# Sample tokens of layer 1 on the prompt's weight chunks, caches in two stretches, new placement tables

## The chip, the cores and the metric

The kernel runs on one core of a Trainium2 chip. The metric is the device time of one execution in microseconds (us), the median over the runs shown; lower is better.

## The reference

One inference step of a two-layer decoder trunk, all in float32, for two groups of tokens: a prompt of 256 tokens (two tiles of 128, called A and B in the kernel) and eight sample tokens, one for each of eight sequences (called S).

- Layer 0 mixes tokens with latent attention. The prompt attends to itself. Each sample token attends to 2048 cached positions of its sequence: 16 pages of 128 rows, a latent of 128 and a rope key of 32 for each row.
- Layer 1 mixes with a gated MLP: `z = gelu(h @ w_in + b_in)` with `w_in` 1024 x 3072, halves `u` and `v`, `v` normed, mixed over 128 positions with causal 128x128 matrices, `(u * s) @ w_out` with `w_out` 1536 x 1024. A sample token opens a new chunk, so its mixing is a scale and a shift.
- After each mixer comes a PEER channel mixer: a query `h @ w_q` (1024 x 2048), 8 heads, for each head the best 16 of 128 x 128 experts by product keys, and then for each token 128 experts: the dot product of `h` with a row of `u_tab` (1024 values), gelu times gate, and the sum of rows of `v_tab` (1024 values) by these weights.
- Before each mixer stands an RMS norm with shift and scale, and behind it a gate, from `silu(c) @ w_mod` (1024 x 6144 for each layer).

The outputs are the two groups' activations, the new cache rows, and the normed `v` rows.

## The kernel before

**Expert slots.** The PEER mixer is cut into 34 steps, a list `STEPS` (L98): `(n, h)` is head h of block n, with n = 0, 1 for tiles A and B in layer 0, and 3, 4 in layer 1; `(2, None)` and `(5, None)` are the sample tokens' steps of layer 0 and layer 1. A prompt step has 16 slots, a sample step 8 (128 rows are 8 tokens x 16 experts), 528 slots in all. For each slot GpSimd issues two indirect DMAs (L813): one gathers 128 rows of `u_tab` (a *U gather*, 512 KB) into a ring of 7 buffers `uring`, the other 128 rows of `v_tab` (a *V gather*, 512 KB) into `vring`. VectorE takes the dot product of each `uring` buffer with the tile (L2046). When a step's 16 dots are there, ScalarE and VectorE make the weights (`gelu`, `tanh`, `weights`), ScalarE turns each weight into a diagonal block (L1566), and TensorE multiplies it with the `vring` buffer into `yacc` (eight matmuls of 64x512, L1274). A buffer is free for the next gather when VectorE (U) or TensorE (V) is done with it.

**Weights.** All other weights come in 183 *chunks* of 768 KB to 1 MB through the SyncE queue (`load_chunk`, L696) into a ring of 4 buffers, `wring`; at the start the empty expert rings hold chunks too. A chunk is loaded when TensorE is done with the chunk four places before it.

**Order.** `schedule()` (L234) returns one list of stages, and every engine runs through it in this order. Each engine's program calls `spot()` after most of its instructions or small groups of them. The spots of an engine are numbered in program order, and a table for each engine (`PLAN_PE`, `PLAN_ACT`, `PLAN_DVE`, `PLAN_SP`) says at which spot which units of expert work or chunk loads stand: `U` a dot, `P` a gelu, `W` the weights of a step (on SyncE, `W` is a chunk load), `V` the matmuls of a slot, `D` a diagonal, `T` a tanh, `Y` the copy of a finished `yacc`, and `N` a small matmul with zeros into `yacc` (`keep_clock`, L1277). `PLAN_POOL` is the order of the gathers (`U`, `V`) and of the cache gathers (`K`, `C`). Nothing of this is decided at run time: an engine waits at each unit until its semaphores allow it, and everything behind it in the engine's order waits too.

**The stages around the change**, in order:

1. Until tile A's first two heads are routed there is no expert work. Then the rest of layer 0 for A and for B runs (with `mod` chunks between), the sample tokens' `mla_in` and `cache_init`, and `cache` 0 and 1: `cache b` is the attention of sample token b over its 2048 cached positions.
2. `peer_out 0` (adds A's expert sum), the gated MLP of tile A (`sgu_v` x8, `sgu_vnorm`, `sgu_u` x8, `sgu_mix`, `sgu_out`), the norm, A's query and routing in layer 1 with `cache` 2 to 4 between the routings.
3. `peer_out 1`, the same for tile B, with `cache` 5 to 7 between the routings.
4. `cache_out`, the output projection of the sample tokens, their norm, `query_s 2` (8 chunks of 1 MB), `topk_s 2`. The routing of a sample step goes out to DRAM and comes back in another layout through 16 small DMAs on SyncE; the U gathers of that step wait for `route_in`. Then `peer_out 3` and `peer_out 2`.
5. Layer 1 of the sample tokens: norm, 16 stages `sgu_s` (each loads again a 768 KB chunk of `sg_w_in`, and runs four matmuls of 32 columns on it), `sgu_s_mix`, `sgu_out 2` (6 chunks of `sg_w_out` again), norm, `query_s 5` (8 chunks of `peer_w_q` again), `topk_s 5`, `peer_out 4`, `peer_out 5`.

In stage group 5 the sample tokens use the very weights that tile B used in group 3, and load them a second time: 16 x 768 KB and 14 x 1 MB.

Of the kernel before, what the change touches and what calls it, by code (L numbers as in the profile page):

```python
# [18 lines left out]
ALU = mybir.AluOpType  # L19
# [6 lines left out]
NT = 8  # L26
# [92 lines left out]
410:VNV 411:V 423:V 425:V 428:V 441:V 442:V 452:V 460:V 461:V 467:VV 478:V 484:V 496:V 500:VVV 512:V 515:V 521:VV
524:V 525:V 528:V 546:V 549:VV 551:VV 561:NV 563:VVVV 566:V 567:V 569:VV 570:VVVVNVVV 571:V 572:VVVV 573:V 574:VV  # L120
583:V 589:VVVV 590:VV 591:VVV 597:V 598:V 599:V 621:V 623:V 624:VVNV 629:VN 630:VV 631:VV 632:V 646:VVV 647:VV
648:VVVV 649:VV 650:V 654:V 658:V 661:VVVV 663:VNVV 666:VVV 667:VVVVVV 668:VV 669:V 678:VV 684:VVVVVVV 686:V 693:V
696:V 697:VVV 698:V 699:VV 701:V 718:V 737:V 755:V 777:V 778:V 781:V 782:V 784:V 804:V 805:V 806:V 807:VVV 811:V 830:N
831:V 832:VVV 835:VVVVV 837:V 841:NVVV 843:VVVV 844:VNVVVVVNVV 845:V 846:V 847:V 852:V 861:VVVV 862:VV 863:V 864:NVV
866:N 872:V 875:V 884:V 888:N 896:N 899:VV 900:VV 902:V 903:NV 908:VVV 910:V 912:V 917:V 919:VVVV 920:VNVV 922:V 923:V
931:V 932:VVN 933:VV 934:VVVVVVVVVV 937:V 938:VVV 939:VVV 941:VNVVV 942:V 946:V 949:V 956:VVNN 957:VVVNV 959:VV
962:VVV 967:VV 975:V 978:V 980:V 998:VV 999:V 1004:V 1007:VVVVVVVV 1008:V 1010:VVNV 1011:VV 1012:V 1013:VV
1014:VVVVNVVVVV 1016:VV 1021:NVV 1023:VV 1026:VV 1033:VV 1037:V 1041:V 1045:VN 1046:N 1048:VVVVV 1051:VV 1052:VVVV
1053:N 1054:NV 1057:V 1060:V 1066:V 1067:V 1070:V 1071:VV 1072:VN 1075:V 1077:VV 1087:NVVV 1088:VV 1090:VVV 1091:VVV
1095:VV 1096:V 1098:VV 1100:V 1101:V 1104:VV 1106:V 1108:N 1110:V 1112:VVN 1113:VV 1114:VV 1115:VVVV 1116:VVVVVVVV  # L130
1117:VVNVV 1118:VVVNNVVVVVVVVVVVV 1119:NVVVV 1121:VVV 1122:V 1123:VVVNN
"""
PLAN_ACT = """
111:T 116:DDDDD 121:D 123:D 131:DDD 132:D 136:DDD 138:D 143:D 146:T 147:DDD 148:D 149:DD 150:DD 154:DDD 158:DD 159:DD
162:DT 165:D 166:D 167:D 168:D 172:D 173:D 181:D 184:D 188:T 189:D 190:DDD 192:DDDDD 194:DDD 195:D 197:D 198:D 199:DT
203:DDD 204:D 205:DDD 211:D 213:DD 216:DDD 220:DD 222:DTD 224:D 227:DDDD 228:D 229:DD 230:D 233:DD 234:DD 237:DDD
# [89 lines left out]
CACHE0 = [sum(CACHES[:i]) for i in range(4)]  # L226


def rope_before(b):

    return b not in CACHE0
# [1900 lines left out]
```

## Time and profile before

| | |
|---|---|
| median of 3 runs | 2020.93 us (2004.1 to 2021.28) |
| profiled execution, first to last instruction | 2136.8 us |
| busy: TensorE, VectorE, GpSimd, ScalarE | 72%, 62%, 55%, 17% |
| mean share in which the DMA engines were busy, 40 slices | 6 to 9 tenths or more in each, 9 in most |
| bytes moved, mean rate | 751.57 MB, 352 GB/s |
| granted TensorE clock, mean | 0.814 |

The profiled execution is 5.7% longer than the median of the runs. All durations below are of the profiled execution. A stretch of time was given to a stage by following the program's order along VectorE's and ScalarE's instructions, line by line.

### The profile page before, as it was taken

The page shows a single profiled execution, that of the slowest core. Times are in us where ns is not written, and L with a number is a line of the kernel's source. Part 1 is how long each engine was busy: PE and PEld are TensorE (multiplying, and loading weights), DVE is VectorE, ACT ScalarE, POOL GpSimd, SP SyncE. Part 2 cuts the span into 40 slices and gives each one's busy share as a digit, 9 for nine tenths or more (in the row PEclk, how much of TensorE's full clock was granted, in tenths as well). Part 3 has the DMA queues.
Part 4 walks back from the last instruction along what each step waited for, and adds up shares of the span by engine and source line. Part 5 has one row for each costly group of instructions (what it writes and reads, how often), then busy time and mean ns, then how long its engine had stood idle before and what let it go on. Part 6 is the DMA issues. An engine that isn't in the chain of part 4 may idle for free.

```text
span 2136.8 us, 25746 instructions
## 1 busy us (share of the span) xinstructions
PE 1549.0 (72%) x9280; PEld 752.4 (35%) x9280; DVE 1321.9 (62%) x3189; ACT 353.4 (17%) x934; POOL 1185.7 (55%) x1097
## 2 busy tenths in 40 slices
PE   5863767867579799878785999897877741563765
PEld 2453233522135346524442456534423310111211
DVE  2369886887776555488676756587885336434442
ACT  0210121111122111112131211131312110010011
POOL 0023665566776645467646645577675257744655
PEclk8887878987687897988887897997988785777777
DMA  9868989999999999999969799999998989999998
GB/s 371 314 236 346 365 330 347 391 396 382 347 346 348 359 404 373 361 414 347 382 212 345 271 375 401 378 345 349 367 337 303 352 309 343 402 417 370 377 349 306
DMA packets 213941, 751.57 MB, mean 352 GB/s; under 512 B 27236, under 2 KB 35628, under 8 KB 213816
## 3 DMA queue, kind: packets, MB, share of 16 engines
q0 software_dynamic: 155136, 564.20, 69.8%
q1 hardware_dynamic: 58680, 185.72, 22.4%
q8 instruction: 75, 1.23, 0.2%
q14 instruction: 50, 0.41, 0.0%
HBM read 747.74 MB, written 2.10 MB: 351 GB/s over the span
## 4 chain that ended last, share of the span: by engine, by line
PE 43%; DVE 14%; DMA 13%; issue 12%; POOL 8%; another core or an unknown queue 7%; ACT 2%; SPq 1%; DVEq 0%; POOLq 0%; ACTq 0%
PE yacc L1274 13%; DMA vring<-in_peer_v,expert 6%; POOL uring L813 4%; PE pp L1062 4%; DVE uring L2046 4%; POOL vring L813 3%; PE pp L1036 3%; PE pp L1125 3%; PE pq L1125 2%; PE ps L1160 2%; PE ps L870 2%; PE pp L1197 1%; DMA uring<-in_peer_u,expert 1%; PE ps L1184 1%
## 5 line engine op out<-in xcount | busy, mean ns | idle before, releaser
L813 POOL DMA_INDIRECT uring<-in_peer_u,expert x512 | 571.5, 1116 | 471.1 <-DVE dots L2046 191.1
L1274 PE MATMUL yacc<-vring,diag 64*64 64x512 f32 x4096 | 659.3, 727 | 230.1 <-DMA vring<-in_peer_v,expert 118.0
L813 POOL DMA_INDIRECT vring<-in_peer_v,expert x512 | 542.2, 1059 | 430.6 <-PE yacc L1274 263.3
L2046 DVE CUSTOM_DVE_ANT_0 uring<-uring,h 128x1024 f32<-128x1024 f32 x512 | 614.9, 1226 | 201.2 <-DMA uring<-in_peer_u,expert 175.7
L1274 PEld LDWEIGHTS yacc<-vring,diag 64*64 64x64 f32 x4096 | 158.0, 154 | 589.1 <-issue 345.5
L1566 ACT ACTIVATE diag<-cst,wts 128x64 f32<-128x64 f32 (+1 forms) x528 | 155.4, 338 | 470.4 <-PE yacc L1274 229.9
L1062 PE MATMUL pp<-hT,wring 128*128 128x128 f32 x1024 | 128.9, 287 | 10.4 <-DMA wring<-in_peer_w_q 4.6
L1062 PEld LDWEIGHTS pp<-hT,wring 128*128 128x128 f32 x1024 | 124.1, 202 | 28.1 <-issue 26.2
L1929 DVE TENSOR_REDUCE arena<-arena 128x16 f32<-128x1024 f32 x64 | 77.8, 1216 | 63.8 <-ACT arena L1505 58.8
L1317 ACT ACTIVATE arena<-ps 128x512 f32<-128x512 f32 (+6 forms) x77 | 39.9, 532 | 253.4 <-remote 76.9
L1125 PE MATMUL pp<-w_uk,arena 128*128 128x512 f32 x128 | 75.3, 677 | 3.4 <-issue 2.7
L1126 PEld LDWEIGHTS ps<-qabs,arena 128*128 128x128 f32 x256 | 50.5, 197 | 65.1 <-issue 65.1
L1125 PE MATMUL pq<-w_uk,arena 128*128 128x512 f32 x128 | 70.2, 636 | 0.5 <-issue 0.5
L870 PE MATMUL ps<-cst,arena 128*128 128x128 f32 (+2 forms) x101 | 19.7, 335 | 63.2 <-DMA out_new_v_s<-arena 22.0
L1831 DVE MAX8 t<-sc 128x8 f32<-128x128 f32 (+1 forms) x68 | 20.0, 294 | 65.5 <-ACT sc L1317 62.9
L1036 PE MATMUL pp<-wring,arena 128*128 128x512 f32 x136 | 59.6, 594 | 0.0
L1046 PE MATMUL ps<-wring,hTs 128*32 128x256 f32 (+1 forms) x384 | 37.1, 500 | 22.1 <-DMA wring<-in_sg_w_in 9.9
L2046 DVE CUSTOM_DVE_ANT_0 uring<-uring,h_rep 128x1024 f32<-128x1024 f32 x16 | 19.6, 1225 | 53.1 <-DMA uring<-in_peer_u,expert_s 53.1
L1804 DVE TENSOR_TENSOR h<-h,pp 128x1024 f32<-128x1024 f32 x8 | 9.8, 1220 | 67.5 <-PE pp L1036 50.8
L870 PE MATMUL ps<-cst,h 128*128 128x128 f32 x72 | 15.1, 337 | 50.3 <-DVE h L1686 42.6
L1160 PEld LDWEIGHTS ps<-arena,kv 128*128 128x128 f32 x256 | 43.5, 266 | 4.1 <-issue 4.0
L1160 PE MATMUL ps<-arena,kv 128*128 128x8 f32 x256 | 44.1, 312 | 0.0
(306 smaller groups left out, 1823.0 us busy)
## 6 DMA issues: line engine op xcount, KB each, us to landing
wring<-in_peer_w_q SPq DMA_DIRECT2D x48, 1024.0 KB
wring<-in_sg_w_in SPq DMA_DIRECT2D x48, 768.0 KB
wring<-in_w_mod SPq DMA_DIRECT2D x35, 1024.0 KB
wring<-in_sg_w_out SPq DMA_DIRECT2D x18, 1024.0 KB
uring<-in_w_mod SPq DMA_DIRECT2D x9, 1024.0 KB, 12.7
wring<-in_mla_w_o SPq DMA_DIRECT2D x9, 1024.0 KB
uring<-in_peer_u,expert POOLq DMA_INDIRECT x512
vring<-in_peer_v,expert POOLq DMA_INDIRECT x512
```

The lines of the kernel that those rows point to most:

```text
L813: pool.indirect_dma_start(ring[:, slot % RING, :], None, table[n // 3], bass.IndirectOffsetOnAxis(ap=idx, axis=0)).then_inc(land[slot % RI ...
L870: last = pe.transpose(out[0:a.shape[-1], r * i:r * i + r], a, ident[0:r, 0:r])
L1036: last = pe.matmul(pp[:, q], lhs[:, P * g:P * g + P], w[:, c, 512 * q:512 * q + 512], start=g == 0, stop=g == 2 * n - 1)
L1062: last = pe.matmul(pp[:, j // 4, P * (j % 4):P * (j % 4) + P], w[:, c, P * j:P * j + P], hT[:, kk, :], start=kk == 0 and j % 4 == 0, stop= ...
L1125: pe.matmul(kn_bank[j % 2][:, i], lhs, w_uk[:, :], start=True, stop=True)
L1126: last = pe.matmul(ps[0][:, H * tile:H * tile + H], lhs, qabs[:, b, :], start=False, stop=True, skip_group_check=True)
L1160: pe.matmul(ps[1][:, 264:272], kv[:, i, :], pr[:, H * i:H * i + H], start=i == 0, stop=False)
L1274: last = pe.matmul(yacc[64 * q:64 * q + 64, r], diag[at, slot % RING, :], v[at, 512 * q:512 * q + 512], start=first, stop=final)
L1317: return act.activation(out, in_, ACT.Copy)
L1566: act.activation(diag[:, slot % RING, 0:base.shape[-1]], base, ACT.Copy, scale=wts[:, p % 2, slot - SLOT0[p]:slot - SLOT0[p] + 1]).then_in ...
L1929: signal(dve.tensor_reduce(ssn[:, 16 * j:16 * j + 16], knsq[:, 1024 * (j % 2):1024 * (j % 2) + 1024].rearrange("p (i d) -> p i d", d=NOPE) ...
L2046: dve.tensor_tensor_reduce(u, u, rows_h[:, :], 1.0, 0.0, ALU.mult, ALU.add, dots[:, p % 2, i:i + 1]).then_inc(u_used, 1)
```

## The change

- **Shared chunks.** `sgu_v B` and `sgu_u B` also run the sample tokens' matmuls (`sample_unit`, four of 32x384 for each chunk) on the chunk that tile B has in `wring`; `sgu_out 1` also makes the sample tokens' output projection, into `pq`; the two `query` stages of block 4 also make the sample tokens' query, into `pq`. The stages `sgu_s` (16), `sgu_out 2` and `query_s 5` are gone, with their 30 chunk loads; a short stage `score_s` does the key scores that stood at the end of `query_s`. 153 chunks are left.
- **Buffers.** The sample tokens' `u`, `v` and scratch lie in the cache tile `kv`, and the gain rows in `kr`; four small loads of the gain move from `sgu_s_mix` to `sgu_v B`, and TensorE's wait there for the store of the sample `v` rows (`v_out`, 80) is gone.
- **Order.** For the sample tokens to be in layer 1 when tile B is, all of their layer 0 comes first. Caches 0 to 2 stand before `peer_out 0`, and caches 3 to 7 between tile A's routings in layer 1; `cache_out` to `topk_s 2` follow them. `peer_out 2` and the sample norm stand before `sgu_v B`. `(2, None)` moves from behind 26 prompt steps to behind 20, `(5, None)` from behind 32 to behind 28. `peer_out 3`, `4` and `5` stand last.
- **Tables.** All five tables are new. `PLAN_PE` has no `N` any more (48 before). At the start SyncE issues 10 chunk loads before the first tile of x, 3 before.

Slots whose dot (U) and matmuls (V) the tables have placed by the end of a stage, of 528, counted in the tables:

| end of stage | U, V before | U, V after |
|---|---|---|
| `cache_init` | 126, 106 | 110, 101 |
| last stage before `peer_out 0` | 170, 135 (2 caches) | 165, 147 (3 caches) |
| last `mod` chunk of layer 1 | 220, 171 | 201, 183 |
| last cache of tile A's routings | 296, 262 (caches 2-4) | 309, 289 (caches 3-7) |
| `topk_s 2` | 426, 405 | 320, 310 |
| norm of the sample tokens for layer 1 | 443, 424 | 336, 328 |
| last norm of layer 1 | 499, 471 | 380, 356 |
| `topk_s 5` | 517, 517 | 417, 405 |

```diff
 def expert_steps():
     a0, b0, a1, b1 = ([(n, h) for h in range(PH)] for n in (0, 1, 3, 4))
-    return a0 + b0 + a1 + b1[:2] + [(2, None)] + b1[2:8] + [(5, None)] + b1[8:]
+    return a0 + b0 + a1[:4] + [(2, None)] + a1[4:] + b1[:4] + [(5, None)] + b1[4:]
...
-CACHES = (2, 3, 3)
+CACHES = (3, 5)
...
-    sgu = lambda t: ([("norm", t, 1, 0)] + [("sgu_v", t, c) for c in range(KD)] + ...
+    sgu = lambda t, *mixed: ([("sgu_v", t, c) for c in range(KD)] + [("sgu_vnorm", t)] + [("sgu_u", t, c) for c in range(KD)] +
+                             [("sgu_mix", t), *mixed, ("sgu_out", t), ("norm", t, 1, 1)])
...
+    era1 = ([("peer_out", 0), ("sgu_init",), ("norm", A, 1, 0)] + sgu(A) +
+            heads(3, (4, 4))[:1] + mods(1, 20, 24) + woven(heads(3, (4, 4))[1:], caches[CACHE0[1]:]) +
+            [("cache_out",), ("proj", S), ("norm", S, 0, 1), ("query_s", 2), ("topk_s", 2)])
+    era2 = ([("peer_out", 1), ("norm", B, 1, 0), ("peer_out", 2), ("norm", S, 1, 0)] + sgu(B, ("sgu_s_mix",)) + [("norm", S, 1, 1)] +
+            heads(4, (4, 4)) + [("score_s", 5), ("topk_s", 5)])
+    return start + era0 + era1 + era2 + [("peer_out", 3), ("peer_out", 4), ("peer_out", 5)]
...
@@ projection
+                            if tile == B and n == 6:
+                                last = quad_matmuls(pq[:, 0], gT_s[:, 32 * g:32 * g + 32], w[:, c, :], QUAD, g == 0, g == 2 * n - 1)
@@ query
+                        if n == 4:
+                            last = quad_matmuls(pq[:, 0], hTs[:, kk, :], w[:, c, :], QUAD, kk == 0, kk == KD - 1)
@@ sgu_v (sgu_u alike, into ps[1])
+                if tile == B:
+                    last = sample_unit(pp[:, 0], w, c, 0)
                 signal(last, "v")
+            def sample_unit(out, w, c, at):
+                last = quad_matmuls(out, hTs[:, c, :], w[:, 0, :], SGQ, c == 0, False)
+                if c == KD - 1:
+                    last = quad_matmuls(out, ones[at:at + 1, 0:32], rows[at:at + 1, :], SGQ, False, True)
+                return last
@@ sgu_s_mix
                 point(k, 1)
-                pe.wait_ge(v_out, 80)
                 after(pe, DVE, k, "gated")
@@ load_mod_bias
+                if row == 0:
+                    sp.wait_ge(cleared, 5)
@@ value_sum
-                    pe.wait_ge(mod_done[DVE], rows_before(FIRST_QUERY))
+                    pe.wait_ge(mod_done[DVE], rows_before(FIRST_QUERY) if h == 0 else len(MODS) // MOD_ROW)
@@ PLAN_PE, its last entries
+1004:V 1013:V 1014:VVVVVVVVV 1015:VVVVVVVVVVV 1032:VVVVVVVVVVVVVVVVVVVVV 1034:VV 1038:VVV 1039:VVV 1040:VVV
+1041:(114 V in one spot)
```

## Rows read from the trace of the kernel before

**Rows 1.** The page: busy us, share of the span, instructions, by engine.

```profile
PE 1549.0 (72%) x9280; PEld 752.4 (35%) x9280; DVE 1321.9 (62%) x3189; ACT 353.4 (17%) x934; POOL 1185.7 (55%) x1097
```

**Rows 2.** The page's DMA totals; two queues: packets, MB, share of 16 engines.

```profile
DMA packets 213941, 751.57 MB, mean 352 GB/s; under 512 B 27236, under 2 KB 35628, under 8 KB 213816
...
q0 software_dynamic: 155136, 564.20, 69.8%
q1 hardware_dynamic: 58680, 185.72, 22.4%
```

**Rows 3.** DMA issues: tensor, queue, times issued, KB each.

```profile
wring<-in_peer_w_q SPq DMA_DIRECT2D x48, 1024.0 KB
wring<-in_sg_w_in SPq DMA_DIRECT2D x48, 768.0 KB
```

**Rows 4.** Windows, whole span: busy us (instructions) by engine, PE clock, DMA share, GB/s.

```profile
0.00:585.00 585.00, 392.14 (x2471) 205.38 (x2471) 405.50 (x1119) 84.89 (x247) 268.66 (x249) 0.81 0.90 348
585.00:725.00 140.00, 106.86 (x594) 55.03 (x598) 92.01 (x177) 33.74 (x68) 95.23 (x87) 0.78 0.94 342
725.00:914.00 189.00, 172.06 (x977) 100.24 (x970) 97.05 (x179) 25.59 (x61) 96.94 (x85) 0.88 0.97 382
914.00:1220.00 306.00, 233.91 (x1299) 114.36 (x1303) 228.41 (x570) 66.40 (x156) 188.91 (x180) 0.82 0.87 327
1220.00:1356.00 136.00, 128.41 (x610) 72.65 (x602) 76.31 (x141) 18.21 (x43) 65.19 (x59) 0.89 0.99 383
1356.00:1668.00 312.00, 257.45 (x1544) 127.33 (x1545) 229.06 (x572) 73.08 (x179) 208.79 (x193) 0.88 0.93 345
1668.00:1725.00 57.00, 40.12 (x364) 16.04 (x364) 22.59 (x73) 8.94 (x35) 16.01 (x18) 0.79 0.95 347
1725.00:1810.00 85.00, 23.66 (x174) 8.51 (x170) 39.12 (x80) 4.75 (x17) 55.02 (x51) 0.63 0.89 321
1810.00:2065.00 255.00, 151.23 (x987) 41.08 (x985) 113.70 (x246) 28.51 (x100) 151.21 (x143) 0.73 0.99 387
2065.00:2137.00 72.00, 43.14 (x280) 11.76 (x280) 18.14 (x35) 9.32 (x30) 39.78 (x39) 0.81 0.87 311
```

**Rows 5.** The same window, of L1274 alone and of L1062 alone: PE busy, PEld busy.

```profile
914.00:1220.00 306.00, 119.90 (x736) 30.28 (x740) 0.82 0.87 327
...
914.00:1220.00 306.00, 15.31 (x128) 14.67 (x128) 0.82 0.87 327
```

**Rows 6.** Windows with fewer or more chunk loads beside the gathers, columns as in rows 4.

```profile
1810.00:1820.00 10.00, 0.60 (x2) 0.00 (x0) 6.40 (x11) 0.00 (x0) 7.84 (x8) 0.50 0.99 374
1880.00:1890.00 10.00, 6.05 (x48) 1.09 (x40) 1.23 (x2) 1.39 (x4) 7.17 (x7) 0.89 1.03 421
1912.00:1966.00 54.00, 18.82 (x151) 6.32 (x151) 32.48 (x72) 3.96 (x13) 27.35 (x24) 0.66 0.97 371
2100.00:2110.00 10.00, 5.80 (x32) 1.09 (x32) 3.70 (x7) 0.00 (x0) 7.86 (x8) 0.68 0.98 371
```

**Rows 7.** The page's two groups of gathers: busy us, mean ns | idle before, releaser.

```profile
L813 POOL DMA_INDIRECT uring<-in_peer_u,expert x512 | 571.5, 1116 | 471.1 <-DVE dots L2046 191.1
...
L813 POOL DMA_INDIRECT vring<-in_peer_v,expert x512 | 542.2, 1059 | 430.6 <-PE yacc L1274 263.3
```

**Rows 8.** Waits, all engines: us in total, times, longest us.

```profile
POOL uring L813 <- issue: 145.5, 469, 1.4
...
PE ps L870 <- DMA out_new_v_s<-arena: 22.0, 1, 22.0
...
POOL uring L813 <- DMA gate_s<-route_g: 14.2, 2, 7.8
```

**Rows 9.** The chain that ended last: start us, us, what; near the end.

```profile
2125.23 6.79 DMA vring<-in_peer_v,expert_s
```

**Rows 10.** VectorE L1854, 1370 to 1410: three routings' experts; first and last start.

```profile
L1854 DVE SCALAR_TENSOR_TENSOR expert<-ef x3: 174/175/176, 1385.1 to 1407.0; 128x16 uint32<-128x16 f32 x3
```

**Rows 11.** VectorE's timeline, end of tile B's norm: start us, us, instruction.

```profile
1232.50 0.69 DVE L1686 TENSOR_TENSOR h<-h,ps 128x512 f32<-128x512 f32 x1
```

More of the change, by code:

```diff
@@ L119 @@
[L119 to L123, printed above, removed]
@@ L224 @@
 MOD_ROW = 4
-CACHES = (2, 3, 3)
-CACHE0 = [sum(CACHES[:i]) for i in range(4)]
+CACHES = (3, 5)
+CACHE0 = [sum(CACHES[:i]) for i in range(3)]
 def rope_before(b):
@@ L345, in labels @@
         return [f"w{i}" for i in range(8)] + ["qT", "s"], [], ["q0", "q1", "qT", "s"]
+    if kind == "score_s":
+        return ["qT", "s"], [], ["qT", "s"]
     if kind == "topk_s":
@@ L362, in labels @@
     if kind == "sgu_out":
-        return ["row"] * (tile != S) + [f"w{i}" for i in range(6)], ["x"], ["row"] * (tile != S)
+        return ["row"] + [f"w{i}" for i in range(6)], ["x"] + ["xs"] * (tile == B), ["row"]
     if kind == "peer_out":
@@ L578, in begin @@
             else:
-                if not (kind in ("sgu_v", "sgu_u", "sgu_s") and SCHEDULE[j][0] == kind):
+                if not (kind in ("sgu_v", "sgu_u") and SCHEDULE[j][0] == kind):
                     j += 1
@@ L686, in chunk_source @@
                     return rows_of(t["peer_w_q"][s[1] // 3][:, D * f:D * f + D], c, 256)
-                if s[0] == "sgu_s":
-                    f, c = s[1] // 8, s[1] % 8
-                    return rows_of(t["sg_w_in"][0][:, SGH * f:SGH * f + SGH], c, P)
                 f = {"sgu_v": 1, "sgu_u": 0}[s[0]]
@@ L739, in _ @@
                     sp.dma_start(su, bcast(t["sg_g_v"], P)).then_inc(gv_in, 16)
+                    for q in range(4 * (tile == B)):
+                        sp.dma_start(gv_s[32 * q:32 * q + NT, :], bcast(t["sg_g_v"][:, SGQ * q:SGQ * q + SGQ], NT)).then_inc(gv_in, 16)
                 spot()
@@ L1052, in sgu_out @@
             def sgu_out(k, tile):
-                projection(k, tile, gT_s if tile == S else su, 6)
+                projection(k, tile, su, 6)
             def query(k, n, h, g):
@@ L1204, in sgu_u @@
                                          ones[32:33, :], start=False, stop=True, skip_group_check=True)
+                if tile == B:
+                    last = sample_unit(ps[1], w, c, 32)
                 signal(last, "u")
@@ L1526, in sgu_v @@
                         last = copy(sv[:, 512 * q:512 * q + 512], (ps[0], ps[1], pq[:, 0])[q][:, :])
+                    if tile == B:
+                        last = copy(sv_s, pp[:, 0, 0:SGQ])
                     signal(last, "v")
@@ L1541, in sgu_u @@
                         last = copy(su[:, 512 * q:512 * q + 512], (pp[:, 0], pp[:, 1], ps[0])[q][:, :])
+                    if tile == B:
+                        last = copy(su_s, ps[1][:, 0:SGQ])
                     signal(last, "u")
-            def sgu_s(k, j):
-                begin(act, k)
-                if j % 8 == 7:
-                    after(act, PE, k, "z")
-                    signal(copy(sv_s if j // 8 else su_s, ps[j // 8][:, 0:SGQ]), "z")
             def sgu_s_mix(k):
@@ L1587, in _ @@
                           cache=cache, sgu_v=sgu_v, sgu_vnorm=sgu_vnorm, sgu_u=sgu_u, sgu_mix=sgu_vnorm,
-                          sgu_s=sgu_s, sgu_s_mix=sgu_s_mix, proj=projection, sgu_out=projection, peer_out=peer_out,
+                          score_s=score_s, sgu_s_mix=sgu_s_mix, proj=projection, sgu_out=projection, peer_out=peer_out,
                           tables=tables)
@@ L1795, in attn_alone, with residual @@
                 point(k, 1)
-            def residual(k, tile, acc):
+            def residual(k, tile, acc, name="x"):
                 h = h_tok[tile][:, :]
@@ L1819, in sgu_out @@
                 residual(k, tile, pp)
+                if tile == B:
+                    residual(k, S, pq, "xs")
             def peer_out(k, n):
```

171 lines of the change are left out of this document (70 added, 101 removed), and 2 rows, old and new, of the table FLOW.

## The prediction, as put on record before the changed kernel ran

> **What bounds it now.** I read the page's totals first: no engine is over 72% busy [rows 1], while 751.57 MB pass in 2136.8 us, 352 GB/s [rows 2]. The two queues' packets fill 69.8% and 22.4% of the 16 DMA engines' time, 92% together: the DMA engines come closest to being full, and every other resource has slack on average. Then the windows by stretch [rows 4]: the reader should see that the DMA share is 0.94 or more in most, and lowest in four: the start, the cache stretch 914 to 1220 (0.87), the return of the sample routing at 1725 (0.89), and the end (0.87). In the cache stretch TensorE is busy 234 of 306 us, VectorE 228: there it is the order on the engines that holds the gathers back. Last, short windows [rows 6]: with gathers alone (at 1810 and 2100) 371 to 374 GB/s pass and GpSimd is busy 7.8 of 10 us; with chunk loads beside them (1880) 421. A gather costs GpSimd about 1.09 us [rows 7] and 0.31 us of issue (145.5/469) [rows 8], 1.40 us for 524,288 bytes: 374 GB/s. So a stretch of gathers alone goes at GpSimd's pace, and chunks ride beside it at no cost up to 421.
>
> **What goes.** 30 chunk loads: 16 of `sg_w_in` at 768 KB, and 8 of `peer_w_q` and 6 of `sg_w_out` at 1024 KB [rows 3], 12.58 + 14.68 = 27.3 MB. Priced at the queue's own packet time (185.72 MB in 22.4% of 2136.8 = 479 us) that is 70 us of full DMA engines; at the mean rate 78 us. This is what the change can win in bytes. On TensorE nothing goes but weight waits: the sample matmuls are moved, not removed. TensorE's wait of 22.0 us for the store of the sample v rows [rows 8] goes too, as do the 48 filler matmuls, which lie in gaps.
>
> **What comes back.** The bytes are saved only if the DMA engines are as full as before, and the new order decides that. I count the slots between two stages from the tables (given with the change) and price each stretch by the slowest of: bytes, TensorE, VectorE with its chains. A gather is 0.524 MB, a pair 1.05.
>
> 1. To `cache_init`: before 585 us, 232 units; after 211. 21 gathers fewer are 11 MB, 31 us at 352 GB/s: 554. But the routings of tile B now stand almost alone (by the tables 35 units from B's first query on, where 76 stood), and VectorE's chain of 11 us for each (three experts' rows from 1385.1 to 1407.0) [rows 10] sets the pace there. From above, 591 (nothing won). I take 580, nearer to that end, since VectorE is busy 405 of 585 us already [rows 4].
> 2. Caches 0 to 2 with 8 `mod` chunks: before, two caches in 140 us. After, 101 gathers and 8 MB, 61 MB: 173 us at 352; TensorE: 107 of 140 us before, one more cache (33 us, below) and 16 more V, about 160. Bounds 173 and 200 (a third cache at 60). I take 185.
> 3. Tile A's MLP and query: TensorE 172 of 189 us, and 29 + 7 V instead of 36: 188.
> 4. Five caches, eight routings and one query. TensorE: of 233.9 us before, 119.9 are 92 slots (736 matmuls by 8), 1.30 each, and 15.3 the query [rows 5]; 98.7 us are left for three caches, 33 each. After: 5 x 33 + 15 + 106 x 1.30 = 318 us. Bytes: 214 gathers and 4 MB, 116 MB, 331 us. Before, TensorE filled 76% of this stretch and 83% of the next cache stretch (257 of 312) [rows 4]. Bounds 331 (bytes) and 318/0.76 = 418; at 0.86, between the bytes and what has been seen, 370. I take that.
> 5. `cache_out` to `topk_s 2`: 57 us before; 32 gathers and 12 MB, some prefetched: 60.
> 6. The sample routing's return, its 8 gathers, dots, weights, `peer_out 2`, norm. Before 85 us (1725 to 1810) with 51 gathers beside; now MLP B waits for it on all engines, with 16 U and 18 V beside, and U gathers are blocked on GpSimd for about 7 us by the return (14.2 for two) [rows 8]. 55 to 85, taken 70.
> 7. MLP B: 136 us before less the norm (1220 to 1233) [rows 11], plus some 10 us of sample matmuls (an estimate: TensorE's 18.8 us from 1912 to 1966 less ten slots at 1.30 leave 6 for the sample output projection), `sgu_s_mix` (at most 54 us before, output projection and a 22.0 us wait in it [rows 6, 8], so now 20 to 30) and a sample norm (12, as B's): 168. Bytes: 72 gathers and 19 MB, 162 us. Both agree.
> 8. Block 4: two queries (16 each) [rows 5], eight routings (12 each with a dot), scores and `topk_s 5` (20, two routings' worth): 148. The V clumps there (24 and 23) lie beside VectorE's routings on other engines.
> 9. The tail has no stages: 111 U and 123 V are left, about 14 of them in the rings, 220 x 1.40 = 308, and 12 for the last slots and `peer_out` [rows 9]: 320. Before, the last 327 us ran at 387 and 311 GB/s [rows 4], so the tail is no slower than what it replaces; it only has no chunks to carry.
>
> The small edits cost nothing that I can see: SyncE's 10 chunks ahead of x put x at about 11 MB (29 us at 387), when the first norm still waits for its `mod` rows at 31; the four small gain loads and the extra copies lie under MLP B's VectorE chain.
>
> Sum: 580 + 185 + 188 + 370 + 60 + 70 + 168 + 148 + 320 = 2089 us, 48 less than 2136.8, a factor of 0.978. On the median of the runs, 2020.93, that is **1975 us**.
>
> The DMA engines would then carry 724 MB in 2089 us, 347 GB/s: the saving of 70 to 78 us, of which 22 to 30 are given back, mostly in points 1, 4 and 6. The Trainium skill, "DMA: Bandwidth & Descriptors", section "Issuing engines are not separate DMA queues", says that DMAs from all engines run on the same 16 DMA engines, and that a second issuing engine saves only the sequencer's time. By that rule the tail would run at the 421 GB/s of rows 6, 274 + 12 = 286 us, and the whole at 2055, 1943 on the runs, which is inside rival (a); this case's rows of gathers alone say 374, and that pace is in the sum.
>
> **Rivals.**
>
> (a) *The bytes decide alone.* The tables keep the DMA engines as full as before. 724.3 MB at 352 GB/s are 2058 us; at the 381 GB/s that the packets' own time gives (751.57 MB in 92.2%), with 130 us of idle for the start and the ends, 2031. Times 0.946: 1921 to 1946 us. For it: 92% is a high share, and the wait for the store is gone. Against: five caches and the sample chain stand where the share was lowest. Chance 0.25.
>
> (b) *The order gives it all back.* Stretches 1 and 4 to 7 each at the middle of their upper halves: 591, 395, 62, 78, 172: 2139 us with the rest, 2110 to 2158 on the profile. 1996 to 2041 us, no change. Chance 0.17.
>
> (c) *Slower: the cache stretch is bound by TensorE.* Its place is between the last `mod` chunk and `topk_s 2`, where 5 x 33 us of cache matmuls and 106 slots stand in one line on TensorE while the chunk ring is idle. At the 76% of before it takes 418 us (+48 to the sum); with it stretch 2 at 200 (+15), stretch 6 at 85 (+15), and stretch 1 at 591 (+11): 2178, 2060 us. It decides from about 0.78 of TensorE's busy share downwards. For it: both cache stretches had 76% and 83%; the tables have clumps (21 V in one spot near the end of the stages), and a clump that waits for gathers holds the stage behind it. Where TensorE was busy 0.6 of 10 us, its clock stood at 0.50, the 1.2 GHz level [rows 6], and no filler matmuls are left. "TensorE: Matmul & The Clock Gate", section "What's actually happening" (the Trainium skill) says that the throttled state is the default and activity releases it; the trace agrees, and by that rule a TensorE that waits in small gaps through the cache stretch would pay (c)'s price. Against: the stretch has less VectorE work per slot, and more gathers between caches fill the rings. Chance 0.20.
>
> That the chunks aren't saved is excluded by the diff: 153 loads stand in the list.
>
> **Numbers.** Forecast 1975 (1955 to 1996): 0.38. Range: from (a)'s 1921, lowered a little, to 2062, which takes in most of (c): 1915 to 2062; outside lie the ends of (a) and (c), 2 in 10. One per cent is about what a measurement can tell here (the runs shown differ by 0.9%): faster than 2000.7 is the forecast and (a), 0.63; within 1% 0.17; slower 0.20.
>
> **What would show it.** Queue q1 at about 158 MB and `sg_w_in` x32, `peer_w_q` x40. The last 300 us with gathers alone at 370 to 380 GB/s, GpSimd busy 0.78, TensorE and VectorE under half. The cache stretch with five caches in 350 to 390 us at about 315 GB/s. A dip in the DMA share between `topk_s 2` and `sgu_v B`. Wrong if the tail runs at 400 or more (then a faster time), or if the cache stretch takes over 400 us.

## The result, and the profile after

The changed kernel takes 2048.8 us (median of 4 runs, 2039.5 to 2052.7), the kernel before 2019.8 in the same session: a ratio of 1.0151, 95% interval 1.0102 to 1.0201. It is 1.5% slower; the forecast was 2.3% faster, so the prediction was wrong. The profiled execution of before that it rested on (2136.8 us) was slower than any of the timed runs, and a second profile of the same kernel, run 1 below, spans 2024.7.

The bytes went as forecast. These are the page's DMA totals, queues and chunk issues of the kernel after (columns as in [rows 2, 3]):

```profile
DMA packets 207827, 724.28 MB, mean 355 GB/s; under 512 B 26756, under 2 KB 35148, under 8 KB 207704
...
q0 software_dynamic: 155136, 564.20, 73.0%
q1 hardware_dynamic: 52568, 158.46, 20.1%
...
wring<-in_peer_w_q SPq DMA_DIRECT2D x40, 1024.0 KB, 11.8
...
wring<-in_sg_w_in SPq DMA_DIRECT2D x32, 768.0 KB, 7.3
```

27.3 MB are gone, and q1's packet time fell from 479 to 410 us. But the share of both queues together is 93.1% of 2037.7 us: some 140 us in which the DMA engines have nothing to move. The second profile of before has this:

```profile
DMA packets 213941, 751.57 MB, mean 371 GB/s; under 512 B 27236, under 2 KB 35628, under 8 KB 213816
...
q0 software_dynamic: 155136, 564.20, 72.2%
q1 hardware_dynamic: 58680, 185.72, 23.6%
```

95.8% of 2024.7, so 85 us idle. The change takes 43 us of packet time away and puts 55 us of idle in its place. By the packets' times in the two traces, before is idle for 56 us up to 713 and for 25 from there to its end. After is idle for 49 us up to 725, and then for 25 in the cache stretch (895 to 1260), 37 from 1331 to 1714 and 21 in the tail. (These sums are some 5 us lower, since here two small queues count as work too.)

Windows of the kernel after by the nine stretches of the prediction (columns as in [rows 4]):

```profile
0.00:538.00 538.00, 349.63 (x2373) 191.93 (x2373) 386.52 (x1083) 85.78 (x236) 238.64 (x224) 0.83 0.92 355
538.00:725.00 187.00, 158.88 (x947) 82.56 (x948) 127.46 (x246) 55.34 (x109) 132.64 (x122) 0.83 0.97 363
725.00:895.00 170.00, 162.00 (x942) 96.64 (x944) 78.90 (x148) 25.92 (x58) 89.87 (x78) 0.91 0.99 387
895.00:1260.00 365.00, 290.33 (x1651) 150.22 (x1651) 305.11 (x716) 99.38 (x208) 252.97 (x229) 0.82 0.93 344
1260.00:1331.00 71.00, 47.23 (x436) 17.97 (x432) 27.80 (x83) 10.58 (x37) 29.46 (x30) 0.81 0.98 379
1331.00:1391.00 60.00, 29.27 (x149) 13.79 (x150) 32.52 (x76) 6.05 (x17) 37.31 (x34) 0.64 0.83 298
1391.00:1558.00 167.00, 155.37 (x871) 74.27 (x875) 94.39 (x190) 23.29 (x57) 89.48 (x75) 0.88 0.93 365
1558.00:1714.00 156.00, 108.32 (x852) 52.41 (x844) 126.74 (x393) 25.47 (x81) 99.64 (x91) 0.83 0.90 329
1714.00:2038.00 324.00, 152.34 (x992) 41.67 (x992) 144.95 (x261) 41.64 (x131) 229.87 (x218) 0.72 0.93 361
```

And the second profile of before, by the stretches of [rows 4]:

```profile
0.00:578.00 578.00, 382.45 (x2455) 201.24 (x2459) 402.20 (x1114) 84.24 (x247) 265.97 (x245) 0.82 0.91 351
578.00:713.00 135.00, 109.11 (x626) 54.73 (x622) 94.83 (x182) 33.63 (x68) 101.52 (x91) 0.79 0.96 364
713.00:893.00 180.00, 168.05 (x969) 98.28 (x958) 97.32 (x180) 25.60 (x61) 100.42 (x84) 0.91 1.00 397
893.00:1153.00 260.00, 213.34 (x1279) 104.94 (x1281) 223.25 (x562) 66.50 (x156) 187.84 (x175) 0.86 0.98 375
1153.00:1280.00 127.00, 125.39 (x615) 71.48 (x607) 80.97 (x150) 17.30 (x40) 64.65 (x60) 0.91 1.02 410
1280.00:1570.00 290.00, 251.78 (x1550) 127.05 (x1551) 229.56 (x571) 74.50 (x180) 212.97 (x197) 0.88 0.99 384
...
1703.00:1954.00 251.00, 148.33 (x985) 39.88 (x989) 114.02 (x247) 28.48 (x101) 157.02 (x143) 0.71 1.00 392
1954.00:2024.00 70.00, 42.77 (x288) 11.77 (x280) 18.13 (x35) 9.37 (x30) 39.66 (x39) 0.82 0.87 320
```

The reader should see two things. First, against [rows 4] the largest part of the first profile's surplus, 46 of 112 us, lies in 914 to 1220 (306 us at a DMA share of 0.87; here 260 at 0.98), and little in the start (585; 578). The hole in the cache stretch on which the prediction built was not there in the second. Second, before holds the DMA engines at 0.98 to 1.02 from 713 to 1570, while after has 0.83 to 0.93 in four of its five stretches from 895 to 1714.

The times at which GpSimd starts its n-th expert gather, with the chunk loads into `wring` and the cache gathers (`K` and `C`) issued by then, are worked out from the two traces and show where the time goes:

```
            before, second profile           after
gather    us    chunks  cache gathers     us    chunks  cache gathers
  384     861     85        12            867     86        16
  608    1242    113        22           1256     97        32
  800    1553    127        32           1654    135        32
  992    1912    165        32           1928    135        32
```

At gather 384 the two kernels are nearly level. At 608 after is 14 us behind, although it has loaded 16 chunks of 768 KB less (12.6 MB, 32 us at before's 392 GB/s); it has 10 cache gathers more (3.3 MB, 8 us). With the bytes at that price the new order has cost some 38 us by there. Then the sample chain, MLP B and block 4 stand in one piece: from 608 to 800 after takes 398 us, before 311. The difference in chunks and cache gathers is 17.7 MB, 45 us; the other 42 of the 87 us are again the order's. From there on after has only gathers, and by gather 992 it has won back 85 of the 101 us.

### The profile page after: what moved, and what is told of

The parts are those of the page before. It is cut to its first block and busy times, and to the rows that moved or that the text cites. A ratio compares the mean times of both kernels' runs of the same rounds, so it can differ in the third digit from the quotient of the medians.

```text
span 2037.7 us, 25438 instructions
## 1 busy us (share of the span) xinstructions
PE 1453.4 (71%) x9198; PEld 721.5 (35%) x9198; DVE 1324.4 (65%) x3189; ACT 373.4 (18%) x934; POOL 1199.9 (59%) x1097
## 5 line engine op out<-in xcount | busy, mean ns | idle before, releaser
L1257 PE MATMUL yacc<-vring,diag 64*64 64x512 f32 x4096 | 603.8, 714 | 306.4 <-ACT diag L1556 186.8
L786 POOL DMA_INDIRECT vring<-in_peer_v,expert x512 | 555.0, 1084 | 336.3 <-PE yacc L1257 202.7
L1257 PEld LDWEIGHTS yacc<-vring,diag 64*64 64x64 f32 x4096 | 153.7, 153 | 659.6 <-issue 390.9
L1556 ACT ACTIVATE diag<-cst,wts 128x64 f32<-128x64 f32 (+1 forms) x528 | 164.0, 342 | 507.3 <-PE yacc L1257 459.8
L1794 DVE TENSOR_TENSOR h<-h,pp 128x1024 f32<-128x1024 f32 x8 | 9.8, 1220 | 87.3 <-ACT h L1300 40.3
L1562 ACT ACTIVATE ew<-ew 128x16 f32<-128x16 f32 (+1 forms) x34 | 7.3, 214 | 313.5 <-DVE ew L1972 313.2
L1300 ACT ACTIVATE arena<-ps 128x512 f32<-128x512 f32 (+5 forms) x73 | 38.0, 536 | 99.7 <-PE ps L843 40.8
L1437 ACT ACTIVATE eg<-ctop,eg 128x16 f32<-128x16 f32 (+1 forms) x34 | 10.4, 305 | 230.9 <-DVE eg L1836 230.9
L906 PE MATMUL ps<-mrows,cst 128*128 128x256 f32 x128 | 37.5, 444 | 12.0 <-DVE top_s L1849 9.7
L2038 DVE DVE_READ_ACCUMULATOR2_ANT dots<- 128x1 f32 x528 | 42.9, 81 | 0.0
```

Of the source, the lines that this page charges most:

```text
L786: pool.indirect_dma_start(ring[:, slot % RING, :], None, table[n // 3], bass.IndirectOffsetOnAxis(ap=idx, axis=0)).then_inc(land[slot % RI ...
L906: last = pe.matmul(out[:, q // 2, 256 * (q % 2):256 * (q % 2) + 256], ident[:, one:one + 1].to_broadcast([P, P]), mrows[:, r, :], start=Tr ...
L1257: last = pe.matmul(yacc[64 * q:64 * q + 64, r], diag[at, slot % RING, :], v[at, 512 * q:512 * q + 512], start=first, stop=final)
L1300: return act.activation(out, in_, ACT.Copy)
L1556: act.activation(diag[:, slot % RING, 0:base.shape[-1]], base, ACT.Copy, scale=wts[:, p % 2, slot - SLOT0[p]:slot - SLOT0[p] + 1]).then_in ...
L2038: dve.tensor_tensor_reduce(u, u, rows_h[:, :], 1.0, 0.0, ALU.mult, ALU.add, dots[:, p % 2, i:i + 1]).then_inc(u_used, 1)
```

## The experiments

All ratios are to the kernel before, with 95% intervals; 0.01 is 20 us. The kernel after stands at 1.0151, with an interval of 10 us to each side. A difference between two edited kernels is that of their ratios, and is no surer than that.

**1. before_again**: the kernel before, profiled a second time, unchanged.

> The kernel before, unchanged, profiled once more. The profiled execution that the prediction's durations come from took 2136.8 us, the timed runs 2004 to 2021 us; the profiled execution of the changed kernel took 2037.7 us and its timed runs 2040 to 2053. Theory A (the profiled execution of before was slowed as a whole, and the factor 0.978 was taken from a stretched base): the new profiled execution takes about 2018 us, with each stretch shorter than in rows 4, above all those in which the DMA engines were full. Theory B (profiling costs this kernel 116 us and the changed one nothing): 2130 us or more again.

2026.5 us, span 2024.7. The 112 us of surplus belonged to one execution, so Theory B falls. Theory A had expected it above all where the DMA engines were full; the most lay where their share was lowest. What slowed that execution no run shows.

**2. before_small**: what the bytes alone are worth in the old order.

```diff
-sp.dma_start(home[:, 0:kk * w].rearrange("p (k n) -> p k n", k=kk), src).then_inc(land, 16)
+m = w // 16 if CHUNKS[n][0][0] == "sgu_s" or CHUNKS[n][0] in (("sgu_out", S), ("query_s", 5)) else w
+sp.dma_start(home[:, 0:kk * w].rearrange("p (k n) -> p k n", k=kk)[:, :, 0:m], src[:, :, 0:m]).then_inc(land, 16)
```

> The kernel before with the sample tokens' 30 second chunk loads of layer 1 cut to one sixteenth of their columns (25.6 MB of 27.3 MB not moved; the sample tokens' layer 1 computes with stale columns). Order and tables as before. Theory 1 (bytes are what bounds, wherever they are saved): 68 to 75 us less than before, about 1948 us. Theory 2 (the end of the kernel is paced by the gathers' issue on GpSimd and by the sample tokens' chain, and chunks ride beside): 0 to 20 us less, 2000 us or more.

1974.3 us, ratio 0.9757 (0.9683 to 0.9831): 49 us (34 to 64) for 25.6 MB, between the two theories, where the queue's own packet time says 66. So the prediction's term of 70 us was too large by some 20, and the new order costs not the 22 to 30 us that it gave back but about 80 (1.0151 less 0.9757, with some 18 to each side).

**3. after_dummy_tail**: chunk loads put back, into the tail of after, 26 of 1 MB that nobody reads.

> The changed kernel plus 26 chunk loads of 1 MB (27.3 MB, as many bytes as the change saves) that nobody reads, one about every 3.7 slots in the tail that has gathers alone. Theory 1 (the tail is bound by bytes): 27.3 MB at 374 to 388 GB/s, 70 to 73 us more than the changed kernel, 2120 us, ratio to before about 1.050. Theory 2 (the tail is paced by GpSimd's 1.40 us for each gather, and chunks ride beside up to 421 GB/s): (122 + 27) MB at 421 GB/s are 354 us where 320 stood, so up to 35 us more; if the pace of the gathers holds wholly, less than 10 us more, ratio 1.015 to 1.033.

2092.9 us, 1.0375 (1.0306 to 1.0443): 44 us more, between the 70 of Theory 1 and the 35 at most of Theory 2. Windows of its tail, and below them the second one in the kernel after:

```profile
1740.00:1800.00 60.00, 26.03 (x160) 6.71 (x160) 20.21 (x36) 5.83 (x19) 38.85 (x38) 0.67 1.01 404
1800.00:2000.00 200.00, 82.55 (x488) 19.61 (x488) 76.88 (x138) 18.16 (x60) 134.03 (x128) 0.66 1.03 420
```
```profile
1800.00:2000.00 200.00, 89.33 (x576) 22.70 (x576) 92.18 (x167) 23.17 (x77) 154.60 (x148) 0.68 1.00 389
```

With chunks beside the gathers 420 GB/s pass, without them 385 (1714 to 2000 of after, share 0.99). But the chunks don't ride at no cost: GpSimd issues 128 gathers in these 200 us, 148 without them. A MB of chunks is paid at 1.6 us here and 1.9 in before_small, where a full DMA engine takes 2.6. By the medians a quarter to two fifths of a chunk's bytes ride in what the gathers leave unused; by the intervals it is between almost nothing and three fifths.

**4. to 7. Which engine holds the cache stretch.** after_light_pe and before_light_pe narrow the key matmuls; after_light_dve and before_light_dve shorten the square sums.

```diff
-pe.matmul(kn_bank[j % 2][:, i], lhs, w_uk[:, :], start=True, stop=True)
+pe.matmul(kn_bank[j % 2][:, i, 0:128], lhs, w_uk[:, 0:128], start=True, stop=True)
```
```diff
-dve.tensor_reduce(ssn[...], knsq[...].rearrange("p (i d) -> p i d", d=NOPE), X, ALU.add)
+dve.tensor_reduce(ssn[...], knsq[...].rearrange("p (i d) -> p i d", d=NOPE)[:, :, 0:16], X, ALU.add)
```

> The kernel after, with one thing left out: the key matmuls of the eight caches (128x512, 16 for each cache) write 128 of their 512 columns, so scores are wrong. In the cache stretch (895 to 1260 us, five caches) these 80 matmuls are 46.3 + 44.2 = 90.5 us of TensorE's 290; about 65 us go, 105 in the whole kernel. Theory T (TensorE's line sets the stretch): it falls to what the bytes want, 344 x 365 / 387 = 325 us, so 30 to 40 us less in all, 2009 to 2019. Theory V (VectorE's line, busy 305 of 365 us there, sets it): less than 10 us, 2039 to 2049. Theory R (neither, the order of gathers in the rings does): less than 10 us too.

> The kernel after, with one thing left out: the square sums of the caches' keys (a reduction of 128x1024, 8 for each cache, 1.215 us each) take 16 of 64 values, so about 35 us of VectorE go in the cache stretch and 55 in the whole kernel. Theory V (VectorE's line sets the cache stretch): 20 to 35 us less, 2014 to 2029. Theories T and R: less than 10 us, 2039 to 2049.

> The same cut of the key matmuls in the kernel before, where three caches at a time stand between gathers and chunks and the DMA share of these stretches is 0.98 and 0.99: 0 to 10 us less under T (there the DMA engines are full already), nothing under V and R: 2010 to 2020.

> The same cut of the square sums in the kernel before: 0 to 10 us less under V, nothing under T and R: 2010 to 2020.

Measured: 1.0105 (1.0055 to 1.0156), 1.0173 (1.0119 to 1.0227), 0.9969 (0.9941 to 0.9997) and 1.0024 (0.9996 to 1.0053). At most 9 us less than the kernel without the cut (6 us in before_light_pe), which the intervals leave open. The cache stretch did not get shorter in either; first after_light_pe, then after_light_dve:

```profile
896.00:1263.00 367.00, 269.84 (x1651) 158.56 (x1655) 305.81 (x719) 97.46 (x208) 255.54 (x229) 0.71 0.93 345
```
```profile
892.00:1255.00 363.00, 290.37 (x1651) 150.22 (x1655) 274.68 (x717) 99.23 (x208) 251.53 (x226) 0.82 0.93 345
```

365, 367, 363 us, the same 344 to 345 GB/s, though VectorE has 30 us less. The cut on TensorE came out smaller than meant, 20 us of 65: the key matmuls fell by 41.5 us (90.5 to 49.0), and the others grew by 21, at a granted clock of 0.71 where it was 0.82. So TensorE's line is not wholly excluded by this run, VectorE's is. In the 365 us GpSimd works 253 and passes some 68 us between gathers (0.30 each for 229); that leaves about 44 us of real waits.

**8. after_light_sample**: the sample tokens' matmuls on tile B's chunks write 32 columns (by a copy of the helper, `narrow_matmuls`, for these calls alone).

```diff
-last = pe.matmul(out[32 * q:32 * q + 32, 0:n], lhs, w[:, n * q:n * q + n], start=first, stop=final)
+last = pe.matmul(out[32 * q:32 * q + 32, 0:32], lhs, w[:, n * q:n * q + 32], start=first, stop=final)
```

> The kernel after, with one thing left out: the sample tokens' matmuls on tile B's chunks (in the gated MLP, its output projection and the query of block 4) write 32 of their 384 or 256 columns, so their results are wrong. In MLP B (1391 to 1558), where TensorE is busy 155 of 167 us, they are 6.8 + 6.8 + 7.7 = 21.3 us; about 17 go, and about 8 in block 4. Theory P (TensorE sets MLP B, and the sample work on it is paid in full): 12 to 20 us less, 2029 to 2037. Theory R: TensorE has the gathers' matmuls to wait for anyway, under 6 us less.

2030.2 us, 1.0056 (1.0027 to 1.0085): 19 us less. Theory P. The matmuls in question in the kernel after (line, tiles, shapes, count | busy us, mean ns), 21.3 us in 1391 to 1558 and, in the last row, 10.2 in block 4's query:

```profile
L1021 PE MATMUL pq<-wring,kv 128*32 128x256 f32 x96 | 7.7, 391 | 0.0
L1021 PE MATMUL pp<-wring,hTs 128*32 128x384 f32 x64 | 6.8, 498 | 0.0
L1021 PE MATMUL ps<-wring,hTs 128*32 128x384 f32 x64 | 6.8, 498 | 0.0
L1021 PE MATMUL pq<-wring,hTs 128*32 128x256 f32 x128 | 10.2, 391 | 0.0
```

The cut takes about 14 us off the first three rows and 6 off the last (4.3 us are left of 10.2). From the first matmul of `sgu_v B` to the last of block 4's query the kernel after takes 218 us, and this one 202, so most of it is paid there. In before the same matmuls stood in a stretch where TensorE had time (busy 148.33 of 251 us, above), while on tile B's chunks it is busy 155 of 167 us. That they were nearly free in before is argued from this, not shown: the cut was not made there.

**9. after_no_return**: the sample gathers take other rows, known earlier, and wait for no routing.

```diff
-if i == 0 and h is None:
-    pool.wait_ge(route_in, ...)
-idx = expert_s[:, i:i + 1] if h is None else expert[n % 3][:, h, i:i + 1]
+idx = expert[n // 3][:, 3, i:i + 1] if h is None else expert[n % 3][:, h, i:i + 1]
```

> The kernel after, with one thing left out: the gathers of the two sample steps take the rows of head 3 of the tile before them in place of the sample tokens' own experts, so GpSimd does not wait for the sample routing to come back from DRAM (15.6 us at 1328, with no chunk loads beside it; VectorE's dots still wait for it). Theory R: 7 to 13 us less, 2036 to 2042, and a DMA share of 0.95 or more between topk_s 2 and the first sgu_v chunk, where it is 0.83. Rival (the stall only shifts work that fits in later): under 4 us.

2047.2 us, 1.0146 (1.0106 to 1.0186): nothing, as the rival had it, but for another reason. GpSimd's waits in 1325 to 1355 (engine, line, releaser: us in total, times, longest us), here:

```profile
POOL uring L784 <- DVE dots L2036: 15.4, 2, 14.0
```

and in the kernel after:

```profile
POOL uring L786 <- DMA gate_s<-route_g: 15.6, 1, 15.6
```

The dots still wait for the return, so after seven gathers GpSimd stands at the ring in place of the routing. The share in that stretch is 0.85, from 0.83. What the return costs when both waits go was not tried.

**10. to 12. The end, and the order of the gathers.** after_small_last puts (5, None) last and alternates U and V from gather 448 of each table on; after_alternate has the alternation alone; after_edf writes GpSimd's whole order anew from after_small_last's trace.

```diff
-return a0 + b0 + a1[:4] + [(2, None)] + a1[4:] + b1[:4] + [(5, None)] + b1[4:]
+return a0 + b0 + a1[:4] + [(2, None)] + a1[4:] + b1 + [(5, None)]
...
-PLAN_POOL (from U 448): UUVVVVVUUVVVUVVUVUUUUUUUUUVUUVUVUVUVVVVU...
+PLAN_POOL (from U 448): UVUVUVUVUVUVUVUVUVUVUVUVUVUVUVUVUVUVUVUV...
```

> The kernel after with the sample step of layer 1, (5, None), last in STEPS, so that a step of 8 slots ends the program as it did before, and from gather 448 of each table on U and V gathers in strict alternation; the last entries of the VectorE and ScalarE tables are written anew for it. Theory R (what costs is where gathers stall with no chunk load in the ring): after issues its last gather 20.6 us before the end, with a stall of 6.6 us, before 10.7 us before the end; 8 to 14 us less, 2034 to 2041. Rival (the end is set by GpSimd's pace alone and the last landings overlap): under 4 us.

> The kernel after with nothing changed but GpSimd's order: from U gather 448 on U and V in strict alternation (as in after_small_last, whose step order is not taken over). after_small_last was about 22 us faster than after. If the order of the gathers gave that: 2027 to 2033. If the short last step gave it: 2043 to 2049.

> after_small_last with GpSimd's order written anew for the whole program from its own trace: at each point the gather whose buffer is free, and of two the one whose consumer came to it first. 339 of 1072 places change. Theory R (gathers held behind another one whose buffer is not free cost the time): 10 to 25 us less than after_small_last, 2002 to 2017. Rival (the stages on TensorE and VectorE set the pace of the consumers, the order only follows): within 5 us of it, 2022 to 2032.

1.0042 (1.0015 to 1.0069), 1.0118 (1.0090 to 1.0146), 1.0055 (1.0034 to 1.0076). The two edits together give 22 us, more than expected. By the ratios the alternation gives 7 of them and the short last step 15. The profiles don't bear that division out. GpSimd's last gathers in the kernel after:

```profile
1999.16 0.93 POOL L786 DMA_INDIRECT vring<-in_peer_v,expert  x1 [0.31 <-issue]
2006.72 0.94 POOL L786 DMA_INDIRECT vring<-in_peer_v,expert  x1 [6.62 <-PE yacc L1257]
2008.42 0.94 POOL L786 DMA_INDIRECT vring<-in_peer_v,expert  x1 [0.77 <-PE yacc L1257]
```

the longest such stall among the last gathers of after_alternate, and two gathers of after_small_last, the second the first of its short last step:

```profile
1997.00 0.94 POOL L786 DMA_INDIRECT vring<-in_peer_v,expert  x1 [1.52 <-PE yacc L1257]
```
```profile
2003.30 0.94 POOL L786 DMA_INDIRECT vring<-in_peer_v,expert  x1 [0.30 <-issue]
2004.54 0.94 POOL L786 DMA_INDIRECT vring<-in_peer_v,expert_s  x1 [0.30 <-PE yacc L1257]
```

The stall of 6.62 us is gone with the short step, but with the alternation alone it is down to 1.52 already. The last 64 of GpSimd's 1088 indirect loads, to the end, take 109 us in after, 99 in after_alternate and 98 in after_small_last. From the last gather to the end it is 20.6, 18.9 and 19.0 us, where before has 10.7. So what the short last step gives by itself stays open, as does half of the 22 us. The order over the whole program (339 of 1072 places) gave nothing: the rival, the consumers set the pace and the order follows. Theory R, as an account of GpSimd's order, falls for this one other order.

**13. to 15. GpSimd's own pace.** after_slow_pool adds four met waits ahead of each of the last 222 gathers, after_memset and before_memset a clear of 128x32 values.

```diff
+if slot >= 417:
+    if spared_n[0]:
+        pool.wait_ge(spared, spared_n[0])
+    pool.memset(spare[:, :], 0.0).then_inc(spared, 1)
```

> The kernel after, where GpSimd executes four more waits, already met, ahead of each of the gathers of the last 111 slots (222 gathers). A gather there takes it 1.059 us and 0.31 us between two, 1.37 in all, and it waits for nothing. If the four waits take d us, theory G (GpSimd's pace sets the tail) expects 222 x d more: at 0.2 us 44 us more, 2093. Rival D (the DMA engines, at a share of 0.99, set it): less than a third of that, since GpSimd's longer gathers (19 of 209 over 1.6 us) would shrink instead.

> The kernel after, where GpSimd clears 128x32 values that nobody reads ahead of each gather of the last 111 slots (222 gathers), and waits for the clear before the next one. If a clear takes d us between two gathers, theory G (GpSimd's pace sets the tail) expects 222 x d more, at 0.2 us 44 us (2093); rival D (the DMA engines set it) less than a third.

> The same clears in the kernel before, where these gathers have chunk loads beside them and fill the DMA engines to 0.95 to 1.00. Theory G and D alike: less than a third of 222 x d, at 0.2 us under 15 us. If it is as much as in the kernel after, GpSimd's pace sets both tails, and the chunk loads ride for nothing in before.

1.0144 (1.0103 to 1.0185), 1.0219 (1.0186 to 1.0252), 1.0066 (1.0042 to 1.0090): nothing, 14 us, 13 us. Inconclusive, as the traces say why. In after_memset:

```profile
1851.95 0.14 POOL L792 MEMSET spare<- 128x32 f32 x1
1852.26 0.94 POOL L795 DMA_INDIRECT vring<-in_peer_v,expert_s  x1 [0.17 <-POOL spare L792]
1853.20 0.14 POOL L792 MEMSET spare<- 128x32 f32 x1
1853.51 0.94 POOL L795 DMA_INDIRECT vring<-in_peer_v,expert_s  x1 [0.17 <-POOL spare L792]
```

From gather to gather it is 1.25 us here, as without the clear: 0.14 + 0.17 take the place of the 0.30 that stood there. The four waits went into time that was free. The clear did so only in part: over 1714 to 2000 the mean from one gather to the next is 1.42 us with it and 1.37 without, which over 222 gathers is 10 of the 14 us. In before's tail the means are 1.76 and 1.77, yet its runs rose by 13 us. So the clears don't tell the two tails apart.

**16. and 17. Masked or additive?** after_two joins after_small_last and after_light_sample; after_all_light adds the cuts of 4, 5 and 9.

> after_small_last and after_light_sample together (the sample tokens' matmuls on tile B's chunks write 32 of 384 or 256 columns). If the two costs are separate: 22 + 19 us less than after, a ratio of 0.995 to before, 2004 to 2010. If the two cuts free the same slack: 2018 to 2027.

> after_two with the narrow key matmuls, the narrow square sums and the sample gathers that wait for no routing as well (these three alone gave 9, 0 and 1 us, in ratios). If the costs are separate and additive: 10 us below after_two, 1994 to 2000. If each stall was masked by another (theory M): 1965 to 1985, near before_small, whose chunk bytes are the same. If the rest is in the gathers and the DMA engines, no better than after_two.

0.9975 (0.9946 to 1.0004) and 0.9898 (0.9844 to 0.9952). Together the two give 36 us, where 41 were the sum; all five give 51, where the single ratios add up to 47. No stall was hidden behind another to speak of. Up to before_small's 0.9757, with chunk bytes within 2 MB of these, 28 us stay open. That is the least: the light kernels lack work that before_small still does, and the same cut of the key matmuls gave 6 us in before too.

## Why the prediction was wrong

**The step that failed first is the balance**: "the saving of 70 to 78 us, of which 22 to 30 are given back". The runs show about 50 us for the bytes (before_small, 49) and about 80 for the new order, so it gives back more than the bytes save.

**The step by which it came to 22 to 30 is the last one**: "Sum: 2089 us, 48 less than 2136.8, a factor of 0.978. On the median of the runs, 2020.93, that is 1975." It takes the first profile's surplus as spread over all work alike. It was not: of the 112 us, 46 lay in 914 to 1220 alone, 22 in 1356 to 1668, 7 in the start. The terms were not stretched by that surplus: points 2 to 9 add up to 1509 us and measured 1500, in plain microseconds, without the factor. Against the 2024.7 of the second profile the sum of 2089 stands for a slower kernel, and even for too slow a one, by the 42 us of point 1.

The range, 1915 to 2062, holds the measured 2049 by luck: it reached so far up for the sake of rival (c), whose mechanism the runs don't bear out. The result lies between the ends of (b), 2041, and (c), 2060; (b), the order gives it all back, is nearest to what happened.

| point | predicted | measured |
|---|---|---|
| 1 to `cache_init` | 580 | 538 |
| 2 three caches | 185 | 187 |
| 3 MLP A, query | 188 | 170 |
| 4 cache stretch | 370 | 365 |
| 5 to `topk_s 2` | 60 | 71 |
| 6 sample return | 70 | 60 |
| 7 MLP B | 168 | 167 |
| 8 block 4 | 148 | 156 |
| 9 tail | 320 | 324 |
| sum | 2089 | 2038 |

By points:

- **The bytes.** 27.3 MB, right; worth about 52 us by before_small's rate, not 70 to 78. That chunks ride beside gathers "at no cost up to 421" is not what after_dummy_tail shows (44 us for 27.3 MB).
- **Point 1** was 42 us high, and came out even under its bound from bytes, 554 (547 from the second profile's 578). The routings of tile B were no brake, and taking the value nearer to "nothing won" was the wrong choice.
- **Point 3** was 18 us high. **Point 4** had the right length, by luck, for a reason that the runs don't bear out. It was argued from TensorE's share of 76% in [rows 4]; TensorE is busy 80% here, the second profile of before has 82%, and neither engine's cut shortened the stretch. Rival (c)'s place and trigger (0.78 of busy share) did not decide. The kernel is slower, as (c) had it, by another path.
- **Point 7** had the right sum from a wrong term: "some 10 us of sample matmuls" are 21.3. **Point 8** has no term for the 10.2 us of them on its query's chunks. Together they cost about 19 us of the whole.
- **Point 9** was close, 324 us for 320: 385 GB/s with gathers alone from 1714 to 2000, TensorE and VectorE under half. The Trainium skill's rule in that point ("DMA: Bandwidth & Descriptors", "Issuing engines are not separate DMA queues") would have made it 286 us; the trace has 324, and after_dummy_tail shows the 420 GB/s it counts on only with chunk loads beside the gathers. What it called "no slower than what it replaces" is where the bytes' gain ends: before ran at 392 in 1703 to 1954. "12 for the last slots" left out a stall of 6.62 us: the last gather starts 20.6 us before the end.
- **The wait for the store** (22.0 us in [rows 8]) was counted as a gain and is gone; the stalls of 15.6, 14.6 and 14.5 us on GpSimd at 1328, 1472 and 1568 took its place. Only the first had been foreseen, in point 6. GpSimd's waits over 1260 to 1600 are:

```profile
POOL vring L786 <- PE yacc L1257: 77.2, 25, 14.5
...
POOL uring L786 <- DMA gate_s<-route_g: 15.6, 1, 15.6
POOL vring L786 <- DVE arena L2000: 14.6, 1, 14.6
...
POOL uring L786 <- DVE expert L1846: 7.8, 1, 7.8
```

The DMA share fell to 0.57 in 1330 to 1350 and to 0.45 in 1470 to 1490. Before has such stalls too (21.7 us at 1585, 17.0 at 1187), but with chunk loads to fill the DMA engines meanwhile: their share is 0.95 to 1.02 there. From the packets' times: from 725 on, the DMA engines of after are idle for 86 us, 26 of them in GpSimd's stalls of over 5 us, 14 behind its last gather, and 46 while it issues gathers with under 1 us between two. In before, from 713 on, these are 24, 5, 4 and 14. So the stalls account for 21 of the 62 us of difference, and gathers that go alone for 32. That chunk loads would fill both is the likeliest account of the 28 us still open, and it is argued, not shown: no run put chunks beside these gathers again at the same bytes.

So of the some 80 us that the new order costs, two edits take back 36: less of the sample matmuls on TensorE's fullest stretch (19 alone), and the end of the program with the alternation (22 alone). Less of the caches' work and of GpSimd's wait for the sample routing take back 15 more, some 6 of which the cut gives in before as well. At least 28 are open, and each of these numbers carries an interval of 10 us or so.

## What to carry to other kernels

Profile a kernel twice before you scale from its rows: if the span is several per cent over the timed runs, compare the surplus stretch by stretch, and set a sum in microseconds against an undisturbed span, never as a factor. Work that is moved onto weights already on the chip saves bytes but can pay for its matmuls nearly in full where TensorE has no time to spare (here it was busy for 155 of 167 us). Loads that look redundant may be what fills the DMA engines beside gathers, so price removed bytes by a run with those loads shrunk (here 1.9 us for each MB, 2.6 by packet time), and test the order that the removal needs by itself. Count progress in one kind of work: a count that mixes cache gathers with expert gathers shows the new order ahead (at 640 of all indirect loads 1256 us against 1272) where by expert gathers it was behind.

## What the hardware showed beyond that

- Narrowing the caches' key matmuls to a quarter of their columns lowered TensorE's granted clock in that stretch from 0.82 to 0.71, nearer to the 1.2 GHz level; the value matmuls, untouched, went from 724 to 786 ns, and of 65 us 20 were saved. The first row is the kernel after, the second after_light_pe:

```profile
L1257 PE MATMUL yacc<-vring,diag 64*64 64x512 f32 x852 | 128.1, 724 | 24.5 <-DMA vring<-in_peer_v,expert 24.2 <-ACT sc L1300 0.2
```
```profile
L1257 PE MATMUL yacc<-vring,diag 64*64 64x512 f32 x852 | 140.7, 786 | 29.0 <-DMA vring<-in_peer_v,expert 28.1 <-ACT diag L1556 0.7 <-ACT sc L1300 0.2
```

  "TensorE: Matmul & The Clock Gate", section "What's actually happening", of the Trainium skill says that activity releases the throttled state; the trace agrees, in that less activity gave some of it back.

- The 0.30 us between two gathers on GpSimd hides four waits that are already met, at no change in the 1.25 us from one gather to the next (after_slow_pool, 1.0144). A clear of 128x32 and a wait for it fit there too in the rows above, but cost 0.05 us a gather in the mean.
- Gathers alone moved 385 GB/s at a DMA share of 0.99, gathers with chunk loads 420 at 1.03: a share near 1 is not the same as full throughput.
